# Taking the products of constants out of the norms and the retention's end in a two-block float32 kernel

**Profiler page.** One profiled execution on the slowest core, in us unless ns is written; L12 is line 12 of the kernel. 1 busy time (PEld: TensorE's weight loads), 2 busy tenths in 40 slices (PEclk: granted clock), 3 DMA queues, 4 the chain that ended last, 5 costly groups with the idle time before them and its releaser, 6 DMA issues.

```text
span 2566.7 us, 41109 instructions
## 1 busy us (share of the span) xinstructions
PE 2486.2 (97%) x16708; PEld 2004.4 (78%) x16708; DVE 1666.6 (65%) x3293; ACT 661.1 (26%) x1765; POOL 73.0 (3%) x96
## 2 busy tenths in 40 slices
PE   6999899999999999999999999999999999999999
PEld 2544547888888886589997867869997877768999
DVE  4857677655777645466673776647774677647785
ACT  3135422111102112112212153333321135232320
POOL 0000000000000001000000001100000000110000
PEclk9999999999999999999999999999999999999999
DMA  8540215555574868335654424135554334125653
GB/s 339 180 124 26 66 34 164 164 164 169 191 275 169 282 227 299 99 112 162 171 165 149 151 80 132 68 103 148 166 175 153 132 119 112 67 78 149 169 177 120
DMA packets 342651, 386.78 MB, mean 151 GB/s; under 512 B 8110, under 2 KB 285190, under 8 KB 330176
## 3 DMA queue, kind: packets, MB, share of 16 engines
q1 hardware_dynamic: 330896, 320.89, 40.0%
q0 software_dynamic: 8832, 57.26, 6.3%
q10 hardware_dynamic: 2736, 6.01, 0.6%
HBM read 383.08 MB, written 1.05 MB: 150 GB/s over the span
## 4 chain that ended last, share of the span: by engine, by line
PE 82%; DVE 9%; issue 3%; ACT 3%; DMA 2%; ACTq 0%; DVEq 0%; SPq 0%
PE acc L1018 33%; PE mx L1018 14%; PE acc L1069 9%; PE acc L1057 9%; PE acc L1079 5%; PE acc L1562 2%; PE acc L1511 1%; PE mx L1916 1%; DMA ring<-in_odd_w_in 1%; DVE arena L3850 1%; PE mx L1372 1%; DVE hT L2861 1%; PE mx L1903 1%; PE mx L1975 1%; PE mx L1318 1%
## 5 line engine op out<-in xcount | busy, mean ns | idle before, releaser
L1018 PE MATMUL acc<-arena 128*128 128x128 f32 (+1 forms) x2248 | 353.8, 300 | 1.0 <-ACT gate L2474 0.5
L1018 PEld LDWEIGHTS acc<-arena 128*128 128x128 f32 x2248 | 309.9, 192 | 16.8 <-ACT gate L2474 0.9
L2829 DVE SCALAR_TENSOR_TENSOR arena<-mod_w,vcols,arena 128x2048 f32<-128x2048 f32 x98 | 228.3, 2348 | 53.5 <-DMA mod_w<-in_w_ada 39.1
L1069 PE MATMUL acc<-hT,ring 128*128 128x256 f32 (+1 forms) x1024 | 250.0, 406 | 2.6 <-DMA ring<-in_odd_w_in 1.8
L1069 PEld LDWEIGHTS acc<-hT,ring 128*128 128x128 f32 x1024 | 193.9, 190 | 56.3 <-issue 29.4
L1018 PE MATMUL acc<-hT,ring 128*128 128x128 f32 (+1 forms) x1368 | 206.1, 301 | 2.8 <-ACT hT L2224 1.4
L3204 DVE TENSOR_TENSOR arena<-ring 128x512 f32<-128x512 f32 (+1 forms) x136 | 91.6, 674 | 179.7 <-PE acc L1018 174.4
L1057 PE MATMUL acc<-ring,hT 128*128 128x512 f32 x448 | 196.3, 599 | 5.7 <-ACT hT L2224 4.6
L1018 PEld LDWEIGHTS acc<-hT,ring 128*128 128x128 f32 x1368 | 184.8, 191 | 16.1 <-issue 6.4
L1018 PE MATMUL acc<-arena,ring 128*128 128x128 f32 (+1 forms) x1256 | 194.2, 298 | 0.0
L1018 PEld LDWEIGHTS acc<-arena,ring 128*128 128x128 f32 x1256 | 171.1, 192 | 7.7 <-issue 0.8
(11 more groups left out here) (529 smaller groups left out, 3851.6 us busy)
## 6 DMA issues: line engine op xcount, KB each, us to landing
ring<-in_w_in SPq DMA_DIRECT2D x28, 2048.0 KB
mod_w<-in_w_ada POOLq DMA_DIRECT2D x48, 1024.0 KB, 5.3
ring<-in_ffn_w_in SPq DMA_DIRECT2D x88, 512.0 KB
ring<-in_w_up SPq DMA_DIRECT2D x88, 512.0 KB
mod_w<-in_mod_w SPq DMA_DIRECT2D x36, 1024.0 KB, 5.0
ring<-in_odd_w_in SPq DMA_DIRECT2D x20, 1024.0 KB
ring<-in_ffn_w_out SPq DMA_DIRECT2D x16, 1024.0 KB
ring<-in_w_down SPq DMA_DIRECT2D x16, 1024.0 KB
```

Source lines behind the costliest of these rows:

```text
L1018: ins = nc.tensor.matmul(out, w[:, k, :], h[:, k, :], start=start and k == 0, stop=stop and k == n - 1, skip_group_check=more)
L1069: ins = nc.tensor.matmul(b[:, 0:hi - lo], w[:, k, P * f:P * (f + 1)], hT[:, k, lo:hi], start=k == 0, stop=k == KD - 1)
L2829: ins = V.scalar_tensor_tensor(acc_, mod_w[:, i % 2, :], vcols[:, at:at + 1], acc_, ALU.mult, ALU.add)
```

**Starting point.**

- time, median of 3 runs (lowest, highest): 2569.84 us (2567.93, 2573.12)
- span of the profiled execution: 2566.7 us
- time of the profiled execution itself: not given apart from its span
- PE busy in that span: 2486.2 us (97%), 16708 products
- DVE busy: 1666.6 us (65%)
- ACT busy: 661.1 us (26%)
- POOL busy: 73.0 us (3%)
- mean granted TensorE clock, of 1.0: 0.995

**Reference program.**

```
def rms_norm(x, g=None):
    xf = x.astype(F32)
    y = xf * lax.rsqrt(jnp.mean(xf * xf, axis=-1, keepdims=True) + EPS)
    if g is not None:
        y = y * g.astype(F32)
    return y.astype(x.dtype)

def modulate(h, shift, scale):
    return h * (1.0 + scale) + shift

x = x + m_lat[2] * y_lat
x = x + m_lat[5] * swiglu(modulate(rms_norm(x, norm_g[layer, 1]), m_lat[3], m_lat[4]), ffn_w_in[layer], ffn_w_out[layer])
```

```
y_lat = gated_head_norm(o_fw + flip(o_bw), p['g']).astype(dt) @ w_out
```

**Modification.** The function `spare` and its two calls are taken out. The product of constants at L1341 stays. No wait, no semaphore and no other instruction changes, and the order of what is left is the same on every engine. The whole diff:

```
--- before.py
+++ after.py
@@ -1329,11 +1329,6 @@
                     if job_ in MOD_SUM_AFTER.get(where, ()):
                         mod_sum()
 
-            def spare(out, n):
-
-                for _ in range(n):
-                    nc.tensor.matmul(out, ones, fconst[:, 0:512], start=True, stop=True)
-
             def feed_forward_norm(use, width, name, f):
 
                 def between():
@@ -1357,8 +1352,6 @@
                 pe.wait_ge(norm_sq, KD * use + KD)
                 nc.tensor.matmul(b[:, 0:width], ones, n_sq[1][:, 0:width], start=False, stop=True,
                                  skip_group_check=True).then_inc(acc_full, 1)
-                if use:
-                    spare(mx[:, 1, :], 3 if width == 512 else 2)
                 fresh[0] = use
 
             def head_pairs(base, between):
@@ -1916,7 +1909,6 @@
                         ins = nc.tensor.matmul(mx[:, 2 + t, :], r_P[:, h % 2, s, P * t:P * (t + 1)],
                                                rv[:, s, 512 * h:512 * (h + 1)], start=s == 0, stop=s == 3)
                     ins.then_inc(ret_o, 1)
-            spare(mx[:, 0, :], 2)
             pe.wait_ge(ret_n, 2 * RET)
             stage("ret_oT")
             transposed(rg, (0, 1), 2)
```

**Outcome.** Change in run time: +0.24%.

The changed kernel took 2574.20 us (median of 14 runs, 2569.16 to 2580.72), the kernel before 2568.65 us in the 14 runs beside them. One of these took 3551.09 us and is left out of the ratio. The ratio is 1.0024, with a 95% interval of 1.0017 to 1.0032: 0.24% slower. The profiled execution took 2575.29 us with a span of 2573.4 us, so 1.9 us lie around a span; the sum of the prediction had put that span at 2573.3 us.

The account below looks back on a forecast made before the run. PE was taken to hold 82% of the last-ending chain. Removing the products gained nothing directly; 4.8 clock falls at 1.38 us added 6.6 us to 2569.84 us, giving 2576.4 us, range 2571.5 to 2581.0 us.

Parts of the forecast that it names:

- The main mechanism: At the eight places PE idles instead of doing spare products, and the clock falls behind some: 6.6 us longer in sum.
- The direct part: At the eight places, removing 36 records (21.3 us of modelled work) gains nothing, since they lie beside waits for ACT and DVE.
- The idle times: PE's new waits: 2.59 us at norm 1, 2.60 at norm 2, 2.13 at the retention's end, 2.17 at norms 3 to 7.
- The chance of 0.6: Chance that the clock falls behind each of the eight places, between bounds 0.5 and 1; gives 4.8 falls.
- eight old idle times: Other PE idle times already in the trace, 1.8 to 2.9 us; the clock fell behind four and stayed at 1.00 behind four.
- by something that the kernel does not set: Claim that whether the clock falls at each of the eight places depends on something outside the kernel.
- The price of 1.38 us: Cost of one clock fall at any of the eight places, the middle between 1.06 and 1.7 us.
- the lower bound: Price of one fall, 1.06 us, from the second block's two layers, one with a fall and one without.
- the upper bound: Price of one fall, 1.7 us, where PE waits for nobody afterwards: half of 3.4 us at half speed.
- No wait is added, no DMA and no queue moves: Claim within the direct part that removing the products has no other effect on waits, DMAs or queues; costed at nothing.
- The rival of no cost: The clock holds at all eight places, so the time stays 2569.8 us; chance 0.12.

Follow-up runs that it names:

- e1: Kernel before with the spare products out only at norms 1, 3, 5 and 7; ratio 1.0016 (1.0007 to 1.0026) to the kernel before.
- h1: Changed kernel plus 14 products of 8 by 8 columns at the start, moving its instruction breaks back; 1.0022 (1.0011 to 1.0032) to the kernel before.
- h2: The changed kernel run again, on the same chip as its variant with 14 added small products; 1.0018 (1.0009 to 1.0027) to the kernel before.
- f1: Kernel before with all 18 spare products kept but 8 columns wide in place of 512; 1.0019 (1.0010 to 1.0028) to the kernel before.
- e2: Kernel before with the spare products out only at norms 2, 4, 6 and the retention's end; 1.0017 (1.0008 to 1.0026) to the kernel before.
- f2: Kernel before with the first spare product at each place kept at 512 columns, the others cut to 8; 0.9998 (0.9989 to 1.0006).
- e3: Kernel before with one spare product at each of the eight places in place of three or two (the run with one each); 1.0013 (1.0004 to 1.0022).
- f3: Kernel before, all spare products kept, plus 57 products of 8 columns behind the first wait of PE's stream; 1.0059 (1.0047 to 1.0071).

**Why the prediction was right, and where not.**

The sign, the size and the range were right: 6.6 us forecast, 5.6 us by the medians (6.2 by the ratio), and 0.24% lies past the 0.2% that the chances were given for. The main mechanism, PE idle and the clock falling behind it, was right too. The way to the sum was not wholly so.

- **The direct part, costed at nothing.** Right at norm 1, by the distance of 0.66 us from ACT's shift; and where an idle time was not followed by a fall, nothing was lost or won: norm 3 to 4 is 211.97 us in e1, h1 and h2 with norm 3 open, as before, and norm 5 to 6 is 212.38 us in h2 with norm 5 open, 212.37 us before.
- **The idle times**, 2.13 to 2.60 us: the changed kernel shows 2.59 us at norms 1 and 2, 2.12 us at the retention's end and 2.16 to 2.23 us at the other five.
- **The chance of 0.6.** Five of eight in the first profile, two of eight in the second, four in h1, six in f1, three of four in e1, one of four in e2: 21 of 40. The step from eight old idle times to eight new ones held, and so did the reading that a place falls in one execution and not in the next: norms 3, 5 and 6 fell in the first profile of the changed kernel and not in the second. By the mean clock, 0.9931 over the 14 runs of the changed kernel against 0.9958 to 0.9962 before, an execution has four to five falls more, against 4.8 in the sum. But that a place falls "by something that the kernel does not set" does not hold for all: of the five profiles in which each was open, norm 1 fell in all and norm 2 in none, with the same idle time (2.59 us, in f1 2.02 us). Among the old ones, the idle time of 1.85 us near 317 us was followed by a fall in all fourteen profiles, that of 1.87 us near 292 us in one. What sets it is open.
- **The price of 1.38 us: too high for half of the places.** Stretches that hold one fall and nothing else cost 0.93 us (norm 1, five profiles, 415.13 to 415.15 us against 414.21), 0.87 and 1.25 us (norm 3), 0.46 to 0.79 us (norm 5), 0.39 to 0.77 us (norm 7). I took the middle between 1.06 and 1.7 us. But I had seen that PE has waits behind the norms ahead of the feed-forwards, and half of the places are such; for them the lower bound itself was too high in all cases but one. Behind norms 4 and 6, which go straight into products in a row, a fall delayed the same products by 1.5 to 1.7 us, near the upper bound (norm 4 in f1, norm 6 in h1 and in the changed kernel, which won 0.3 us of it back later). The mean over executions is about 1.1 us by the estimate above.
- **"No wait is added, no DMA and no queue moves": the step that failed.** No instruction was added, but PE's stream became shorter, and its breaks moved further into runs of small products in each layer of the second block. That is worth 2.2 to 2.5 us in the profiles by the stretches, and by the clock of all runs 0.5 us, give or take 1.2 us, is left for it in h2. The clock term comes to 4.6 to 5.3 us (0.0027 to 0.0031 less clock). So 6.6 us came near to the total partly by luck: a price that was somewhat too high stood in for a term that was missing.
- **The rival of no cost** fell: the clock fell behind idle times of 2.16 to 2.59 us, in two profiles of the changed kernel and at five places. The Trainium skill, page "TensorE: Matmul & The Clock Gate", section "Why this matters for your kernels", allows longer idle gaps than these; the trace does not agree.

What is shown: the falls and their price at norms 1, 3, 5 and 7; that the loss goes with them (f1 against f2, and the clock over all runs); and the place of the waits by instruction number. What is argued and not shown: that the waits come of fetching the next block of instructions; the profile names no releaser, and no packet lands at their end. What stays open is what the waits cost in the mean: f2 against the run with one each speaks for it, and h1 and h2 do not differ beyond their intervals, though their profiles do.

**What to carry to other kernels.**

Before taking out filler work on TensorE, ask what the engine does in its place: if it is a wait of two microseconds, read the granted clock behind waits of that length in the same trace, and price a fall by a pair of equal stretches, one with it and one without, at that kind of place. One profile shows one execution; the granted clock of all runs tells how many falls there are in the mean. When a change only deletes or adds a few instructions, also look for waits that the profile puts down to nobody in runs of very short instructions elsewhere, and compare with a version whose stream has the old length.

**What the runs showed of the hardware that was not expected.**

PE can wait at the end of a block of 256 of its own instructions in a run of very short ones. In the inversion of the delta rule, starts of small products lie 0.50 to 1.05 us apart at the 18,882nd, 19,138th, 28,610th and 28,866th instruction (or the one behind it), in each of the kernels e3, changed and h2, and nowhere there in before; the DMA queue for instructions moves no packet during such a wait. And a product of 8 columns is not always next to nothing: 28 records with 8-column weights took 0.86 us at the start of h1, six with 128-column weights 0.73 us at norm 1 in f1, at a clock of 1.00, and 114 of these 24.49 us at the start of f3, where the profile has no record of the clock yet:

```profile
6.76 0.86 PE L1396 MATMUL mx<-fconst 128*8 128x8 f32 x28 [6.76 <-DMA fconst<-in_const_f]
```
